# All experts as TensorE products under a one-hot gate matrix, in place of gathered expert rows

**Profiler page.** One profiled execution on the slowest core, in us unless ns is written; L12 is line 12 of the kernel. 1 busy time (PEld: TensorE's weight loads), 2 busy tenths in 40 slices (PEclk: granted clock), 3 DMA queues, 4 the chain that ended last, 5 costly groups with the idle time before them and its releaser, 6 DMA issues. The chain is left out here.

```text
span 4799.2 us, 31795 instructions
## 1 busy us (share of the span) xinstructions
PE 2004.8 (42%) x8760; PEld 1695.4 (35%) x8760; DVE 3778.6 (79%) x7049; ACT 643.5 (13%) x1480; POOL 2898.2 (60%) x2349
## 2 busy tenths in 40 slices
PE   4867366646321587363214774651214434210000
PEld 3746254535211475253213663541213423210000
DVE  0234978696899696978997887879988777898978
ACT  1211121110101131101011211110011111000000
POOL 0000067466775676557767575668767866788776
PEclk7768666858655658577657586675655666655555
DMA  5315299869987899799979997999879999999989
GB/s 130 127 55 164 67 204 216 209 200 342 346 313 263 323 362 376 251 330 362 330 264 329 313 395 283 322 351 344 308 276 363 397 335 361 369 334 322 388 318 343
DMA packets 529921, 1401.81 MB, mean 292 GB/s; under 512 B 47760, under 2 KB 223376, under 8 KB 528976
## 3 DMA queue, kind: packets, MB, share of 16 engines
q0 software_dynamic: 317856, 1149.91, 67.8%
q1 hardware_dynamic: 210656, 245.41, 16.1%
q10 hardware_dynamic: 1232, 4.46, 0.2%
HBM read 1379.68 MB, written 19.92 MB: 292 GB/s over the span
## 5 line engine op out<-in xcount | busy, mean ns | idle before, releaser
L523 POOL DMA_INDIRECT ring<-in_peer_u,idx x1152 | 1464.7, 1271 | 928.1 <-DVE hid L1444 589.6
L523 POOL DMA_INDIRECT ring<-in_peer_v,idx x1152 | 1415.2, 1228 | 532.2 <-issue 335.9
L1450 DVE SCALAR_TENSOR_TENSOR acc<-ring,wk,acc 128x1024 f32<-128x1024 f32 (+1 forms) x1152 | 1475.3, 1281 | 129.4 <-DMA ring<-in_peer_v,idx 108.0
L1444 DVE CUSTOM_DVE_ANT_0 ring<-ring,xt 128x1024 f32<-128x1024 f32 (+1 forms) x1152 | 1400.9, 1221 | 196.3 <-DMA ring<-in_peer_u,idx 115.8
L567 PE MATMUL PS<-xnT,wring 128*128 128x256 f32 (+2 forms) x3840 | 865.5, 394 | 941.1 <-ACT tmp L1045 785.9
L567 PEld LDWEIGHTS PS<-xnT,wring 128*128 128x128 f32 x3840 | 759.6, 224 | 1042.5 <-issue 880.3
L532 POOL DMA_DIRECT2D xt<-xn_scr x9 | 5.5, 607 | 424.1 <-DMA xn_scr<-tmp 424.1
L571 PE MATMUL PS<-wring,xnT 128*128 128x256 f32 (+1 forms) x864 | 215.6, 412 | 73.0 <-DMA wring<-in_w_in 70.5
L571 PEld LDWEIGHTS PS<-wring,xnT 128*128 128x128 f32 (+1 forms) x864 | 172.5, 203 | 114.9 <-DMA wring<-in_w_in 76.3
L571 PE MATMUL PS<-wring,M 128*128 128x256 f32 (+1 forms) x576 | 154.1, 435 | 108.4 <-DVE tmp L1351 77.0
L567 PE MATMUL PS<-Q,wring 128*128 128x256 f32 (+2 forms) x640 | 139.0, 375 | 105.2 <-DVE M L1165 42.6
(11 more groups left out here) (174 smaller groups left out, 2469.2 us busy)
## 6 DMA issues: line engine op xcount, KB each, us to landing
wring<-in_w_in SPq DMA_DIRECT2D x110, 1024.0 KB
wring<-in_peer_query SPq DMA_DIRECT2D x40, 1024.0 KB
wring<-in_w_out SPq DMA_DIRECT2D x20, 1024.0 KB
ring<-in_peer_u,idx POOLq DMA_INDIRECT x1152
ring<-in_peer_v,idx POOLq DMA_INDIRECT x1152
bias<-rel_scr SPq DMA_DIRECT2D x80, 144.0 KB
wring<-in_w_branch_a SPq DMA_DIRECT2D x10, 1024.0 KB
wring<-in_w_branch_b SPq DMA_DIRECT2D x10, 1024.0 KB
```

The lines of the kernel that those rows point to most:

```text
L523: pool.indirect_dma_start(ring[0:rows, row_no % R, :], None, table, bass.IndirectOffsetOnAxis(ap=idx[0:rows, at:at + 1], axis=0))\
L1444: dve.tensor_tensor_reduce(row, row, xt[0:rows, s, :], 1.0, 0.0, ALU.mult, ALU.add, hid[0:rows, q % 2, k:k + 1]).then_inc(ring_used, 1)
L1450: dve.scalar_tensor_tensor(out=acc[0:rows, s, :], in0=row, scalar=wk[0:rows, q % 2, k:k + 1], in1=acc[0:rows, s, :], op0=ALU.mult, op1=ALU ...
```

**Old kernel.**

- median of 3 runs: 4783.12 us (4780.62 to 4789.62)
- profiled execution: time, span: 4800.9 us, 4799.2 us
- VectorE (DVE) busy: 3778.6 us, 79%
- GpSimd (POOL) busy: 2898.2 us, 60%
- TensorE (PE) busy: 2004.8 us, 42%, x8760
- ScalarE (ACT) busy: 643.5 us, 13%
- moved by DMA: 1401.81 MB, mean 292 GB/s
- mean granted TensorE clock: 0.652 of full speed

**Reference program.**

```python
def peer(x, w_query, sub_keys, u_tab, v_tab):
    q = (xt @ w_query).reshape(n, PEER_HEADS, 2, PEER_HALF)
    s = jnp.einsum('nhpd,phkd->nhpk', q, sub_keys)
    sv, si = lax.top_k(s, PEER_TOPK)                    # 16 of 128, twice
    comb = (sv[:, :, 0, :, None] + sv[:, :, 1, None, :]).reshape(n, PEER_HEADS, 256)
    cv, ci = lax.top_k(comb, PEER_TOPK)
    i1 = take_along_axis(si[:, :, 0], ci // 16); i2 = take_along_axis(si[:, :, 1], ci % 16)
    idx = i1 * N_KEYS + i2
    gate = jax.nn.softmax(cv, axis=-1)
    # each block of tokens:
    hid = gelu(einsum('nd,nhkd->nhk', xb, u_tab[ib]), approximate=False)
    return einsum('nhk,nhkd->nd', (gb * hid), v_tab[ib])
```

**Patch.** No rows are gathered. Ahead of everything, beside the first group's mixing, the table u is read in 128 blocks of 128 rows, turned on TensorE and stored in DRAM (unit T). After a group's selection, TensorE turns the selected sub-key numbers and gates, VectorE makes one-hot rows from them, and one 128x128 product per token gives a 128x128 matrix that holds the token's gate at each chosen expert and zero elsewhere; ScalarE copies these and stores them in parts of 32 tokens (gate_quad, keep_quad, one_hot). Then a pass over all 16384 experts runs for the group, in 16 chunks of 8 blocks: products of turned u with the tokens (H), copies and gelu by half chunk (A), times the gates (M), products with v (V), sums on VectorE. The slices of the next group's mixing, cut finer than before and with the attention pipelined one step deeper, stand between the units of the pass in each engine's order. Both kinds of unit use banks 6 and 7 of PSUM, which the mixing no longer uses.

```diff
-def expert_units(g):
...
+def dense_units(g):
+    if g < 0:
+        return [("T", b, 0, 0) for b in range(NKEY)]
+    units = [("X", 0, 0, 0)]
+    for c in range(NC + 1):
+        if c < NC:
+            for j in range(CK):
+                units.append(("H", c, j, 0))
+                if j == 3:
+                    units.append(("A", c, 0, 0))
+                if j == 5:
+                    units.append(("M", c, 0, 0))
+                if j == CK - 1:
+                    units.append(("A", c, 1, 0))
+                if c == 0 and g > 0 and j in (1, 3, 5):
+                    units.append(("F", g - 1, j // 2, 0))
+                if c == 1 and j == 1:
+                    units.append(("M", 0, 1, 0))
+        if c >= 1:
+            for half in range(2):
+                for p in range(CK // 2):
+                    units.append(("V", c - 1, half, p))
+                    if 1 <= c < NC and half == 0 and p == 1:
+                        units.append(("M", c, 1, 0))
+    if g == NG - 1:
+        units += [("F", g, step, 0) for step in range(3)]
+    return units
...
+def interleave(mix, unit):
+    for g in range(-1, NG):
+        units = dense_units(g)
         costs = slices(g + 1) if g + 1 < NG else []
         steps = mix(g + 1) if g + 1 < NG else iter(())
         spent = at = 0
...
-                    rows = next(steps)
+        for n, u in enumerate(units):
+            while at < len(costs) and spent <= sum(costs) * n / len(units):
+                next(steps)
                 spent += costs[at]
...
+    ut_scr = nc.dram_tensor("ut_scr", (NKEY, P, D), F32, kind="Internal").ap()
+    g_scr = [nc.dram_tensor(f"g_scr{g}", (NKEY, P, width(g)), F32, kind="Internal").ap() for g in range(NG)]
...
+            def store_turned(b):
+                pool.wait_ge(ut_cp_a, b + 1)
+                pool.wait_ge(ut_cp_d, b + 1)
+                pool.dma_start(ut_scr[b], utst[:, b % UST, :]).then_inc(ut_out[b % UST], 16)
...
+            for g in range(-1, NG):
+                for u in dense_units(g):
+                    kind, c, j, p = u
+                    if (g, u) not in stream:
...
-                    gathers(m, *heads)
-                    m += len(heads)
+                    n = stream[g, u]
+                    if kind == "H" and j % 4 == 0:
+                        hf, gc = j // 4, g * NC + c
+                        if c == 0:
+                            parts_stored(pool, parts_to[g + 1])
+                        if gc >= 1:
+                            pool.wait_ge(d_gated, 2 * (gc - 1) + hf + 1)
+                        b0 = c * CK + 4 * hf
+                        pool.dma_start(gb[:, hf, :, 0:width(g)], g_scr[g][b0:b0 + 4].rearrange("a p t -> p a t"))\
+                            .then_inc(gb_in[hf], 16)
+                    if n >= RS:
+                        pool.wait_ge(block_used, n - RS + 1)
+                    if kind == "T":
+                        pool.dma_start(ring[:, n % RS, :], u_tab[c * P:(c + 1) * P, :]).then_inc(block_in[n % RS], 16)
+                        if c >= 3:
+                            store_turned(c - 3)
+                        if c == NKEY - 1:
+                            for b in range(NKEY - 3, NKEY):
+                                store_turned(b)
+                            for r in range(UST):
+                                pool.wait_ge(ut_out[r], 16 * NKEY // UST)
+                    elif kind == "H":
+                        pool.dma_start(ring[:, n % RS, :], ut_scr[c * CK + j]).then_inc(block_in[n % RS], 16)
+                    else:
+                        b = c * CK + 2 * p
+                        pool.dma_start(ring[:, n % RS, :].rearrange("p (t d) -> p t d", t=2),
+                                       v_tab[b * P:(b + 2) * P, 512 * j:512 * (j + 1)]
+                                       .rearrange("(t p) d -> p t d", p=P)).then_inc(block_in[n % RS], 16)
         @block.tensor
...
+                    for q in range(3):
+                        mm = pe.transpose(PS[:, 4, q * P:q * P + rows], ig[0:rows, ti, q, :], ident[0:rows, 0:rows])
+                    mm.then_inc(ig_tr, 1)
...
+                def gate_quad(q):
+                    n = quad_no[q]
+                    pe.wait_ge(hot_made, n + 1)
+                    if n >= 2:
+                        pe.wait_ge(gq_copied, n - 1)
+                    for t in range(4):
+                        mm = pe.matmul(PS[:, 2 + n % 2, t * P:(t + 1) * P], hotB[:, n % 2, t, :], hotA[:, n % 2, t, :],
+                                       start=True, stop=True)
+                    mm.then_inc(gq_done, 1)
...
+                if kind == "T":
+                    for half, copied, done in ((0, ut_cp_a, ut_tr), (1, ut_cp_d, block_used)):
+                        if c >= 1:
+                            pe.wait_ge(copied, c)
+                        for k in range(4):
+                            kk = 4 * half + k
+                            mm = pe.transpose(PS[:, 6 + half, k * P:(k + 1) * P], slot[:, kk * P:(kk + 1) * P],
+                                              ident[:, :])
+                        mm.then_inc(done, 1)
+                elif kind == "H":
...
+                    for k in range(DK):
+                        mm = pe.matmul(PS[:, 6 + j % 2, 0:W], slot[:, k * P:(k + 1) * P], xe[:, k, 0:W],
+                                       start=(k == 0), stop=(k == DK - 1))
+                    mm.then_inc(block_used, 1)
+                else:
+                    tiles = GROUPS[g]
+                    if p == 0 and j == 0:
+                        pe.wait_ge(d_gated, 2 * (g * NC + c) + 2)
+                        pe.wait_ge(d_copied, g * NKEY + min(c + 2, NC) * CK)
+                        if c == NC - 1:
+                            pe.wait_ge(d_added, added_to(g, c - 1, 1))
+                    for t in range(2):
+                        for ti, (tid, rows, c0) in enumerate(tiles):
+                            if p == 0 and t == 0 and j == 1:
+                                pe.wait_ge(d_added, added_to(g, c, 0) - (len(tiles) - 1 - ti))
+                            mm = pe.matmul(PS[0:rows, 6 + ti, :], wt[:, c % 2, 2 * p + t, c0:c0 + rows],
+                                           slot[:, t * 512:(t + 1) * 512],
+                                           start=(p == 0 and t == 0), stop=(p == CK // 2 - 1 and t == 1),
+                                           skip_group_check=True)
+                    mm.then_inc(block_used, 1)
+            interleave(mix, unit)
...
+                def keep_quad(q):
+                    _, ti, t = q
+                    n = quad_no[q]
+                    c0 = tiles[ti][2]
+                    first = t // TG * TG
+                    pn = part_no[g, ti, first]
+                    act.wait_ge(gq_done, n + 1)
+                    if t == first and pn >= 2:
+                        act.wait_ge(g_out[pn % 2], 16 * (pn // 2))
+                    act.activation(gst[:, pn % 2, :, t - first:t - first + 4].rearrange("p a t -> p t a"),
+                                   PS[:, 2 + n % 2, :].rearrange("p (t a) -> p t a", t=4), ACT.Copy).then_inc(gq_copied, 1)
+                    if t == first + TG - 4:
+                        act.wait_ge(gq_copied, n + 1)
+                        act.dma_start(g_scr[g].rearrange("a p t -> p a t")[:, :, c0 + first:c0 + first + TG],
+                                      gst[:, pn % 2]).then_inc(g_out[pn % 2], 16)
...
+                if kind == "T":
+                    act.wait_ge(ut_tr, c + 1)
+                    if c >= UST:
+                        act.wait_ge(ut_out[c % UST], 16 * (c // UST))
+                    act.activation(utst[:, c % UST, 0:512], PS[:, 6, :], ACT.Copy).then_inc(ut_cp_a, 1)
+                elif kind == "H":
...
+                    act.activation(wt[:, c % 2, j, 0:W], PS[:, 6 + j % 2, 0:W], ACT.Copy).then_inc(d_copied, 1)
+                elif kind == "A":
+                    W = width(g)
+                    act.wait_ge(d_copied, g * NKEY + c * CK + 4 * j + 4)
+                    view = wt[:, c % 2, 4 * j:4 * j + 4, 0:W]
+                    act.activation(view, view, ACT.Gelu).then_inc(d_gelu, 1)
...
-                    if kind == "u":
-                        dve.tensor_tensor_reduce(row, row, xt[0:rows, s, :], 1.0, 0.0, ALU.mult, ALU.add,
-                                                 hid[0:rows, q % 2, k:k + 1]).then_inc(ring_used, 1)
...
+                def one_hot(q):
+                    _, ti, t = q
+                    n = quad_no[q]
...
+                    if n >= 2:
+                        dve.wait_ge(gq_done, n - 1)
+                    for k in range(4):
+                        dve.tensor_scalar(hotA[:, n % 2, k, :], iota[:, :], igT[:, ti, 0, t + k:t + k + 1],
+                                          igT[:, ti, 2, t + k:t + k + 1], ALU.is_equal, ALU.mult)
+                    dve.tensor_tensor(hotB[:, n % 2], iota[:, :].unsqueeze(1).to_broadcast([P, 4, NKEY]),
```

(241 more changed lines are left out.)

642 lines of the change are left out of this document (344 added, 298 removed).

**Predicted.** VectorE was taken to bound the kernel before, with work moving to TensorE (3.6 ms). About 850 us to the first pass, 3.45 ms of TensorE-filled passes and 360 us of last-pass loads gave about 4670 us, range 4150 to 5250.

**Effect.** Slower: a run takes 35.4% more time than it did.

The kernel with the change takes 6470.45 us (median of 10 runs, 6456.89 to 6480.27); before took 4780.09 us (4765.85 to 4791.12, 10 runs). The ratio is 1.3539, 95% interval 1.352 to 1.3559: slower by 1.69 ms, where the forecast was 4670 us with a range of 4150 to 5250.

What follows compares the result with a forecast made beforehand.

Steps and rivals of the forecast that it cites:

- the price of a column: Both expert products on TensorE: 2.3 million columns at about 0.83 ns each, 1.91 ms.
- the small products: Turning u and building gates on TensorE: 2112 small products at an estimated 125 ns, 0.26 ms.
- The first pass: Its start, after first mixing with turning beside it, all eight heads' selection and gate stores: about 850 us instead of 448.
- TensorE's mixing work: Mixing on TensorE, before 2004.8 us at mean clock 0.65 with gaps: estimated 1.45 ms in a dense stream.
- filled to 85%: Between first mixing and last pass: mixing slices wait in order for ScalarE and VectorE, so TensorE's work takes 3.45 ms.
- the last pass: Final pass over the experts, without mixing: its loads take 360 us, more than its TensorE work.
- its 2.95: TensorE work between the first mixing and the last pass, in ms, before allowing for filling to some 85%.
- The load term: Loads of the last pass: 143 MB at about 400 GB/s, 360 us.
- The strongest way to slower: Gate stores: 557,000 pieces of 128 bytes at 59 ns hold DMA engines 2.0 ms, kernel about 5500 us; slower overall 0.40.

**Why the prediction was wrong.**

**The main cause.** The change moves the expert work to TensorE, and TensorE, not the memory system and not the order of the engines, sets the new time: it is busy 5972.9 of 6468.6 us, 4087.5 of them in the two expert products. A float32 matmul costs TensorE about four cycles per column. It stands in the trace as two records, and at granted clock 1.00 (2.4 GHz) 48 records of 256 columns fill 10.00 us, 0.81 ns or two cycles per column for each record. At four cycles, 1.67 ns, the 2.29 million columns of the two products make 3.82 ms; they took 4.09 ms, 1.78 ns per column. The forecast had 1.91 ms for them, and this gap of 1.9 to 2.2 ms is about the size of the whole miss, 1.80 ms (6470.45 against 4670 us). With the same columns read as bfloat16 the two products took 1413.6 us and the kernel 4486.58 us in one execution, below the 4776.51 us of the kernel before in the same comparison.

**The step that failed: the price of a column.** The prediction read two windows at granted clock 1.00, in which 48 records of 256 columns filled 10 us and 125 of 192 filled 20 us, and took each record for one matmul: 0.83 ns per column, 1.91 ms. The pace per record was right; each matmul has two. The trace of the kernel before shows that as soon as the counts are held against the program. Two lines of its page:

```profile
L571 PE MATMUL PS<-wring,M 128*128 128x256 f32 (+1 forms) x576 | 154.1, 435 | 108.4 <-DVE tmp L1351 77.0
...
L584 PE MATMUL PS<-ident,tmp 128*128 128x128 f32 (+1 forms) x144 | 31.7, 411 | 360.6 <-ACT tmp L851 241.7
```

The first is the output product: 4 weight blocks x 9 token tiles x 8 slices are 288 matmuls, and 576 records stand there. The second is the transposes of the two norms: 9 tiles x 2 x 8 are 144, and 144 stand there. So a float32 product is counted twice and a transpose once. In the kernel after, eight matmuls of 512 columns took 7.11 us, 1.74 ns per column; with bfloat16 operands eight took 1.97 us, 0.48 ns per column, 28% of it. The Trainium skill, "FP8 and Floating Point Precision", section "TensorE Precision Notes", states that true FP32 takes four passes through the array. The traces agree nearly: the float32 matmul took 3.6 times as long as the bfloat16 one.

**The same error in the small products.** The gate products and the turning of u were put at 0.26 ms for 2112 products; they took 288.1 + 184.2 = 472.3 us. The 1088 gate products are 2176 records; the 1024 transposes were priced as one record each, which they are, and took 180 ns against 125 in the estimate. The first pass started no later than forecast all the same.

**What held.** The first pass starts at 842 us; the forecast had 850. TensorE, with the turning of u in this stretch, is busy only 557.84 us of it. TensorE's mixing work was put at 1.45 ms and is 5972.9 less 4087.5 and 472.3, 1413 us. TensorE was expected to be filled to 85% between the first mixing and the last pass; it is 97%. That does not show that in-order waits cost less than feared, as each product took twice the time forecast and covers more of them: with the shorter bfloat16 products TensorE was busy 645.22 of 800 us, 81%, in a stretch with mixing beside it. Doubling only the price of a column in the forecast's sum gives, as an estimate, 0.85 ms for the first mixing, 0.44 ms for the last pass and 4.64 ms of TensorE's work between them (its 2.95, plus 1.91 less the 0.22 of the last pass), which is 5.46 ms at 85% or 4.78 at 97%: 6.1 to 6.75 ms in all, around the 6.47 measured.

**The last pass.** The forecast had it held by its 143 MB of loads, 360 us. Its first product has 1024 matmuls of 128 columns and its second 256 of 512 columns, which at 1.67 ns per column are 437 us; it took 511 us, with TensorE busy 462.85 us and the DMA share at 0.82. TensorE holds it too, through the same price of a column. The load term itself was close: in the bfloat16 run, where the loads do hold the last pass, it took 383 us from its first product to the end, at a DMA share of 1.00.

**The strongest way to slower was the wrong one.** The prediction gave "slower" a chance of 0.40, above all by the gate stores in 128-byte pieces: at 59 ns a packet, the mean of another queue, they were to hold the DMA engines for 2.0 ms. The time did end on the slower side, but not through them. They took 9.0% of the span, 0.58 ms. With the gate matrix kept so that a store writes 16 KB in one piece, the kernel took 6416.84 us, 54 us less. The packets of 128 bytes took 16.7 ns on average, 7.7 GB/s per engine; in whole pieces the same queue moved the same bytes at 25.4 GB/s per engine (75.76 MB in 2.9% of 16 engines' 6416.5 us). The Trainium skill, "DMA: Bandwidth & Descriptors", section "Specifications", asks for transfers of at least 512 bytes for line rate. The 128-byte packets agree with that; where between 128 bytes and whole pieces the rate is reached, no run here shows. The price is real, but the DMA engines had room: they were 0.56 to 0.58 busy in the four passes beside mixing.

**That TensorE sets the time was tested by itself.** With half of the first product's sum left out and all else as it was, the kernel took 5666.54 us: 889 us of TensorE work less gave 804 us of time less. A rival by which the DMA, the stores or waits on ScalarE and VectorE held the pass would have left the time near 6470 us. The bfloat16 run rules it out a second time, by 1984 us less with the same loads and stores.

**What to carry to other kernels.**

Before a rate is read off a trace, hold the count of its records against the count of instructions in the program, for one group whose number is easily worked out. Price dense work in place of sparse by the engine that gets it, at its full cost for the data type: here all 16384 experts for each token, in place of the 128 picked, were slower with float32 products and came out ahead with bfloat16 ones, which drop the lower two bytes of every operand. Where the engine that sets the time is 97% busy, costs elsewhere are worth little: whole stores in place of 557056 small pieces gave 54 us, and cheaper products gave 1984. Gelu, copies and top-k were not tested here.

**What the runs showed of the hardware.**

- A float32 matmul left two MATMUL and two LDWEIGHTS records (10240 for 5120 matmuls); a bfloat16 one left one of each (5120 for 5120). A float32 transpose left one record (1024 for 1024).
- A weight load of 128x128 took 190 ns at the median in float32 and 97 ns in bfloat16 read with a step of two elements:

```profile
L934 PEld LDWEIGHTS PS<-xe,ring x10240: 186/190/338, 841.8 to 6428.6; 128*128 128x128 f32 x197
```

```profile
L938 PEld LDWEIGHTS PS<-xe,ring x5120: 96/97/258, 843.9 to 4454.4; 128*128 128x128 bf16 x197
```

  The first fence is the kernel after, the second the run with the upper two bytes (min/median/max ns, first and last start). With float32 products of 128 columns the records still followed each other at 114 ns (128 in 14.53 us), less than the 190 ns of one weight load's record, so the loads ran beside the products, and their records overlapped each other too.
- The granted clock stayed at 0.99 to 1.00 for 5.6 ms with TensorE 91 to 98% busy (the windows from 842 us on), and fell to a mean of 0.57 in the last 484 us of the bfloat16 run, where TensorE was idle for 35% of the time, 120 of 484 us of it waiting on loads.
